# Down projection of a feed-forward group issued between the gate and up chains of the next group

## What was changed

The down projection of group gi becomes 32 units, each one chain of four matmuls with its eviction. For the groups 0 to 9 these units are put on the background list `bg` after the group, and `hook()`, which `proj_fm` calls behind every chain of 16 matmuls, takes two of them (`bg_rate` is 2). A group has 16 such calls, so the 32 units of a group run in the next one, the last two behind its last up chain. The units of the last group run behind it as before. ACTB is now tracked for each half of the tokens. The loads, their place in the program and the buffers are as they were.

```diff
@@ -338,7 +338,22 @@
             WD = [sb("wd%d" % i, [128, D], BF16, st) for i in range(2 * G)]
             SG = [sb("sg%d" % i, [128, 512], F32, st) for i in range(2)]
             sgi = [0]
-            for gi in range(NF // G):
+            NG = NF // G
+
+            def down_unit(gi, oc, hf):
+                bk = bank('C')
+                for j in range(G):
+                    s = (gi % 2) * G + j
+                    mm(PS[bk][:], WD[s][:, oc * 128:(oc + 1) * 128], ACTB[s][:, hf * 512:(hf + 1) * 512],
+                       j == 0, j == G - 1, [('wd', s), ('actb', s, hf)], bk)
+                sl = slice(hf * 512, (hf + 1) * 512)
+                dve(lambda: nc.vector.scalar_tensor_tensor(
+                    out=HB[:, oc, sl], in0=PS[bk][:], scalar=0.5, in1=HB[:, oc, sl],
+                    op0=ALU.mult, op1=ALU.add),
+                    [('ps', bk), ('h', 'main', oc, hf)], [('h', 'main', oc, hf)])
+
+            for gi in range(NG):
+                bg_rate[0] = 2
                 for j in range(G):
                     f = gi * G + j
                     s = (gi % 2) * G + j
@@ -363,25 +378,19 @@
                             [('ps', gb)], [('sg', qi)])
                         dve(lambda: nc.vector.tensor_tensor(out=ACTB[s][:, hf * 512:(hf + 1) * 512], in0=q[:],
                                                             in1=PS[bk][:], op=ALU.mult),
-                            [('sg', qi), ('ps', bk)], [('actb', s)])
+                            [('sg', qi), ('ps', bk)], [('actb', s, hf)])
 
                     proj_fm(Wgu, 2 * f + 1, KC, lambda k, hf: XN[:, k, hf * 512:(hf + 1) * 512], [512, 512],
                             ev_up, xnk(), 'B')
-                for oc in range(KC):
-                    for hf in range(2):
-                        bk = bank('C')
-                        for j in range(G):
-                            s = (gi % 2) * G + j
-                            mm(PS[bk][:], WD[s][:, oc * 128:(oc + 1) * 128], ACTB[s][:, hf * 512:(hf + 1) * 512],
-                               j == 0, j == G - 1, [('wd', s), ('actb', s)], bk)
-                        sl = slice(hf * 512, (hf + 1) * 512)
-                        dve(lambda oc=oc, sl=sl, bk=bk: nc.vector.scalar_tensor_tensor(
-                            out=HB[:, oc, sl], in0=PS[bk][:], scalar=0.5, in1=HB[:, oc, sl],
-                            op0=ALU.mult, op1=ALU.add),
-                            [('ps', bk), ('h', 'main', oc, hf)], [('h', 'main', oc, hf)])
-                        hook()
-                        if gi == NF // G - 1:
-                            stat_acc(HB, oc, hf, 512, 'main', (6, 7), 2)
+                drain_all()
+                if gi < NG - 1:
+                    bg.extend(lambda gi=gi, oc=oc, hf=hf: down_unit(gi, oc, hf) for oc in range(KC) for hf in range(2))
+            bg_rate[0] = 1
+            for oc in range(KC):
+                for hf in range(2):
+                    down_unit(NG - 1, oc, hf)
+                    hook()
+                    stat_acc(HB, oc, hf, 512, 'main', (6, 7), 2)
             drain_all()
             T.barrier()
```

## What the kernel has to compute

```python
D_MODEL = 2048; BATCH = 4; SEQ = 2048
D_FF = 11 * D_MODEL // 4                      # 5632
def swiglu(x, w_gate, w_up, w_down):
    return (jax.nn.silu(x @ w_gate) * (x @ w_up)) @ w_down

h = x
h = h + 0.5 * swiglu(rmsnorm(h, ffn1_norm), ffn1_w_gate, ffn1_w_up, ffn1_w_down)
h = h + hybrid_mixer(rmsnorm(h, mix_norm), positions, w_in, pool_w, pool_scale, w_out)
h = h + memory_cross_attention(rmsnorm(h, cross_norm), rmsnorm(mem, mem_norm), w_cq, w_ck, w_cv, w_co)
h = h + 0.5 * swiglu(rmsnorm(h, ffn2_norm), ffn2_w_gate, ffn2_w_up, ffn2_w_down)
out = rmsnorm(h, final_norm)
```

## Where the time went without the edit

| | before |
|---|---|
| time, median of 3 runs | 4542.54 us |
| the profiled execution: its own time | 4540.72 us |
| its span | 4539.2 us |
| TensorE busy | 4061.1 us (89%) |
| VectorE busy | 1577.3 us (35%) |
| chain that ended last: share of TensorE | 85% |
| gate and up matmuls (and others on XN), x11136 | 2457.2 us busy, 153.0 us idle before them |
| down matmuls, x4224 | 1010.1 us busy, 51.1 us idle before them |
| TensorE waiting for an activation (ACTB) | 14.3 us in 33 waits, longest 0.5 us |
| TensorE waiting for a down eviction (L378) | 1.7 us in 4 waits |
| down evictions L378, x1056 | 729.5 us busy, mean 691 ns |
| loads wd<-w1d x88, 512 KB each | 13.3 us from issue to landing |
| loads wfm<-w1gu x176, 512 KB each | 6.6 us from issue to landing |

### One profiled run, no edit

One profiled execution on the slowest core, in us unless ns is written; L12 is line 12 of the kernel. 1 busy time (PEld: TensorE's weight loads), 2 busy tenths in 40 slices (PEclk: granted clock), 3 DMA queues, 4 the chain that ended last, 5 costly groups with the idle time before them and its releaser, 6 DMA issues.

```text
span 4539.2 us, 49849 instructions; the slowest of 8 cores (4524.3 to 4539.2 us)
## 1 busy us (share of the span) xinstructions
PE 4061.1 (89%) x18472; PEld 1769.9 (39%) x18472; DVE 1577.3 (35%) x2276; ACT 523.8 (12%) x904; POOL 314.6 (7%) x597
## 2 busy tenths in 40 slices
PE   3999999997897999999997888577897999999996
PEld 1343444343443344344443444245332443443442
DVE  2323323324334422332334444331445224223324
ACT  2000000002221000000012222121102000000002
POOL 0000000000001000000000000001111000000000
PEclk9999999998998999999998999799998999999998
DMA  5354354342536335435422331249233453353332
GB/s 127 65 92 66 61 84 79 56 74 58 120 70 112 61 66 91 67 61 83 80 38 43 62 62 36 37 74 152 40 54 59 78 87 59 66 93 65 61 65 74
DMA packets 108153, 326.50 MB, mean 72 GB/s; under 512 B 11536, under 2 KB 22032, under 8 KB 107920
## 3 DMA queue, kind: packets, MB, share of 16 engines
q0 software_dynamic: 85776, 281.19, 37.6%
q1 hardware_dynamic: 22144, 42.13, 2.9%
HBM read 589.74 MB, written 14.68 MB: 133 GB/s over the span
## 4 chain that ended last, share of the span: by engine, by line
PE 85%; DVE 8%; DMA 4%; issue 2%; ACT 1%; DVEq 0%; ACTq 0%; SPq 0%; POOL 0%; POOLq 0%
PE ps L218 84%; DVE XN L273 2%; DMA HB<-xT_oth 1%; DVE RS L271 1%; DMA wfm<-wcv 1%; DVE rd L808 1%; DVE den L644 1%; DVE actb L364 1%; DMA posi<-pos_oth 1%; DMA wfm<-wck 0%; DVE HB L273 0%; PE ps L473 0%; DMA wfm<-wcq 0%; DMA mf<-memT 0%; DVE och L814 0%
## 5 line engine op out<-in xcount | busy, mean ns | idle before, releaser
L218 PE MATMUL ps<-XN,wfm 128*128 128x512 bf16 (+1 forms) x11136 | 2457.2, 382 | 153.0 <-DVE XN L273 80.7
L218 PEld LDWEIGHTS ps<-XN,wfm 128*128 128x128 bf16 x11136 | 1089.8, 99 | 1491.5 <-issue 251.1
L218 PE MATMUL ps<-actb,wd 128*128 128x512 bf16 x4224 | 1010.1, 377 | 51.1 <-DVE actb L364 14.3
L378 DVE SCALAR_TENSOR_TENSOR HB<-ps,HB 128x512 f32<-128x512 f32 x1056 | 729.5, 691 | 384.0 <-PE ps L218 384.0
L364 DVE TENSOR_TENSOR actb<-sg,ps 128x512 bf16<-128x512 f32 x264 | 181.5, 688 | 1643.7 <-PE ps L218 1643.7
L218 PEld LDWEIGHTS ps<-actb,wd 128*128 128x128 bf16 x4224 | 346.4, 96 | 724.4 <-issue 463.6
L362 ACT ACTIVATE sg<-ps 128x512 f32<-128x512 f32 x264 | 157.7, 597 | 2611.8 <-PE ps L218 2611.8
L218 PE MATMUL ps<-sqg,ONF 128*128 128x512 f32 (+1 forms) x480 | 236.0, 592 | 78.2 <-ACT sqg L244 78.1
L222 POOL DMA_DIRECT2D wfm<-w1gu x176 | 93.2, 532 | 1776.1 <-PE ps L218 1767.3
L244 ACT ACTIVATE sqg<-HB 128x512 f32<-128x512 f32 x224 | 141.0, 630 | 244.3 <-PE ps L218 185.4
L218 PEld LDWEIGHTS ps<-sqg,ONF 128*128 128x128 f32 x480 | 92.1, 195 | 130.6 <-issue 103.8
(11 more groups left out here) (142 smaller groups left out, 1193.7 us busy)
## 6 DMA issues: line engine op xcount, KB each, us to landing
wfm<-w1gu POOLq DMA_DIRECT2D x176, 512.0 KB, 6.6
wd<-w1d POOLq DMA_DIRECT2D x88, 512.0 KB, 13.3
wfm<-w2gu POOLq DMA_DIRECT2D x88, 512.0 KB, 6.7
wfm<-win POOLq DMA_DIRECT2D x68, 512.0 KB, 5.2
wd<-w2d POOLq DMA_DIRECT2D x44, 512.0 KB, 13.2
HB<-xT_oth SPq DMA_DIRECT2D x2, 4096.0 KB, 52.5
HB<-xT_own SPq DMA_DIRECT2D x2, 4096.0 KB, 18.9
wfm<-wck POOLq DMA_DIRECT2D x16, 512.0 KB, 10.4
```

What stands on the lines that cost most here:

```text
L218: T.op('pe', lambda: nc.tensor.matmul(out, lhsT, rhs, start=start, stop=stop), reads, [('ps', bk)])
L378: dve(lambda oc=oc, sl=sl, bk=bk: nc.vector.scalar_tensor_tensor(out=HB[:, oc, sl], in0=PS[bk][:], scalar=0.5, in1=HB[:, oc, sl], op0=ALU. ...
```

## Expected

TensorE was taken to bound the feed-forward groups. From 4542 us, plus 608 us for 27 stalls and the lowered clock behind them, minus 123 us gained by mixing, came 5027 us, 8 times in 10 between 4920 and 5120 us.

## Timing with the edit

Run time went up by 8.2%.

The changed kernel takes 1.0817 times as long as the kernel before (95% interval 1.0761 to 1.0873); on 4542.54 us that is about 4914 us.

A forecast was written before the change was run, and what follows sets the result against it.

The forecast's parts named there:

- The main cause: At group boundaries, weight loads stand behind WD loads waiting for the last down chains, so TensorE has nothing loaded: 608 us lost.
- The number of stalls, 27: At group boundaries: stalls hit groups 2 to 10 of each of three feed-forwards, 27 x 22.5 = 608 us lost.
- The length of a stall: TensorE at a group boundary, idle until the first weight tile lands: 20.5 us each, from 21.3 us at the last feed-forward's start.
- The lowered clock behind a stall: TensorE's first matmuls behind each stall run slower: 2 us each; 16 had taken 4.95 us instead of 3.4 us.
- The gain: Down chains mixed with gate/up matmuls: bank wait (3.7 us a group) and last activation wait (0.4 us) go; 123 us over 30 groups.
- The sum: Whole kernel: 4542 + 608 - 123 = 5027 us; slower by over 2% had chance 0.94.
- The way to the other side: Weight loads not behind WD loads, stall under 4 us: some 4420 us; chances: faster by over 2% 0.03, within 2% 0.03.
- A row read wrongly: GpSimd before the change: weight loads follow the WD loads at 6.4 us spacing, well ahead of their use.

## Review

### Why the prediction was right on the direction and too high on the size

**The main cause.** The four WD loads of a group stand ahead of its eight weight loads in the order in which GpSimd issues. The change moved the last reader of the WD buffers to the very end of the group just ahead. So GpSimd waited 52.4 us at the WD loads, with the weight loads behind them, and TensorE reached each group boundary with no weight tile loaded. Only then did four WD loads and five weight loads go out in one burst: 27 stalls, 447.9 us. With these four loads alone put behind the eight weight loads, the changed kernel took 4406.78 us instead of 4909.56 us, 0.9711 times the kernel before; with the same order of waits made in the kernel before, nothing mixed, that one took 5093.41 us instead of 4540.72 us. The prediction named this mechanism, and both runs show it.

**The number of stalls, 27.** As forecast: groups 2 to 10 of three feed-forwards, since groups 0 and 1 find buffers that nobody has read. With one set of WD buffers instead of two in the kernel before, where only group 0 does, there were 30 stalls.

**The length of a stall, put at 20.5 us.** This is the term of the sum that was mis-sized: the mean is 447.9 / 27 = 16.6 us, so 27 x 3.9 = 105 us too much. The prediction took it from one stall, the 21.3 us at the start of the last feed-forward. The first three stalls of the changed kernel were indeed 20.27, 20.35 and 19.39 us; from the sixth on they were 15.3 to 17.5 us. In the 20 us from 255 to 275 the core's DMA moved 136 GB/s, in the stall from 2401 to 2417 us 181 GB/s:

```profile
255.00:275.00 20.00, 0.06 (x1) 0.00 (x0) 1.29 (x2) 0.00 (x0) 4.76 (x9) 0.61 0.91 136
2401.00:2417.00 16.00, 0.35 (x2) 0.02 (x1) 1.57 (x3) 0.00 (x0) 4.76 (x9) 0.67 0.95 181
```

The stall lasts about as long as the four WD loads and the first weight tile need: five loads of 512 KB are 2.62 MB, and by these rates that is an estimated 19.3 and 14.5 us. Why the transfer gets faster was not isolated; what the traces suggest is that the cores burst together at first and drift apart later. Core 2, which reached the first boundary early, had 16.51 us there and 14.9 to 15.6 us at all 26 others. Core 6 had 20.27 us at the first and 15.45 us at the ninth, where its DMA moved 200 GB/s. Counted from each core's own first instruction, core 2 went on 8 us ahead of core 6 behind the first boundary (267.56 and 275.33 us) and 28 us ahead behind the ninth (1068.75 and 1096.99 us). The cores ended at 4860.1 to 4907.9 us, and core 2 spent 292.3 + 136.4 = 428.7 us in waits for gate and up tiles where core 6 spent 483.0 us. No run changed the overlap of the cores alone, so this stays a reading of the traces.

**The lowered clock behind a stall, put at 2 us.** It is 2.2 us: 13 matmuls in the 5 us behind the first stall at a granted clock of 0.54, and full clock from there. The Trainium skill, "TensorE: Matmul & The Clock Gate", section "HAM oscillation — how this bites in real kernels", describes matmuls that start cold at every tile because the wait for a DMA let the clock fall. The trace agrees: each chain of 16 behind a stall took 5.0 to 6.5 us, and 3.45 us elsewhere.

**The gain, put at 123 us.** The mixed groups took 82.9 us instead of 87.08 us, 30 x 4.2 = 126 us. The reason given, every second down chain waiting for one of two banks, holds: the kernel before with four banks for its down chains and nothing else changed took 4438.35 us, 102 us less, and a group fell from 87.08 to 83.93 us. The starts of the evictions show the wait itself: 0.24 us at every second chain with two banks, none with four.

**The sum.** Forecast +485 us; the spans differ by 368.7 us. Of the 116 us between them 105 us are the length of the stall, 3 the gain, and 9 the waits at the start of the second and third feed-forward, which became shorter (18.0 and 17.0 us instead of 23.1 and 21.3 us); the clock, 5 us more than forecast, goes the other way, and 4 us are left without an account. The likeliest time, 5027 us, was 2.3% too high, and 4914 us, by the ratio, lies just under the range that began at 4920 us; with the interval of the ratio it is 4888 to 4939 us.

**The way to the other side** was a stall under 4 us, with a time of 4420 us. The two do not belong together: 4420 us is the kernel before less the whole gain, with no stall at all, and 27 stalls of 4 us would add 108 us. It did not come about here, but the changed kernel with its WD loads behind the weight loads is the case without a stall, with 4406.78 us.

**A row read wrongly.** The prediction has the weight loads of the kernel before at a spacing of 6.4 us. That is the idle time of GpSimd before each; they start 6.9 us apart (240.44 and 247.35 us). No term of the sum rests on it.

### What to carry to other kernels

When work is delayed to mix it with later work, its buffers come free later too: look for the next write to each of them, and for what stands behind that write in the same queue. A load that must wait belongs behind the loads that need not; here four instructions moved down by eight places turned 8% slower into 3% faster. And a stall taken from one row is one case of it, best read at several places and with the transfer rate beside it.

### What the runs showed that was not expected

The wait for a bank was hardly in the table of waits. The kernel before shows 1.7 us in 4 waits of TensorE for a down eviction:

```profile
PE ps L218 <- DVE HB L378: 1.7, 4, 0.4
```

yet four banks took 102 us off. On core 1, where all 4224 down matmuls are recorded in both kernels, their busy time fell from 1009.3 us (0.239 us each) with two banks to 936.5 us (0.222 us each) with four, and the idle time before them from 52.7 to 13.0 us. So about two thirds of the wait were booked as busy time, and one third as idle time, of which the table of waits lists those 1.7 us. The Trainium skill, "Perfetto Trace Analysis", section "Tensor Engine Instruction (MATMUL, LD_WEIGHTS)", says that the end of a TensorE instruction is estimated and not observed; here the evictions of two banks start 0.24 us further apart at every second chain, and most of that lies inside the modelled ends. The count of matmuls in a window, or the starts of the evictions, gave it; the table of waits did not.

The same burst of nine loads had its first weight tile ready after 20.3 us at one time and after 15.3 us at another, with nothing changed in the program.
